# Two cached key pages gathered after the query rows are kept, two gate loads issued ahead of a bias table

## The diff under test

In SyncE's program the issue of the first two `gr` loads (1 MB each) and of the bias table (514 KB) change places. In GpSimd's program a wait stands ahead of the gather of the third key page: it and the fourth are issued when ScalarE has written the query rows (`q_kept`). The work and the bytes are the same.

```diff
@@ -656,8 +656,8 @@
             load(sp, "qa", 4)
             load(sp, "qr")
             sp.wait_ge(kv_scaled, HA + HR + 1)
+            load(sp, "gr", 0, 2 * LOAD)
             const_load(sp, bias_dec[:], "bias_dec", past_in)
-            load(sp, "gr", 0, 2 * LOAD)
             sp.wait_ge(r_kept, 1)
             sp.dma_start(io["state_p"], state_row[:]).then_inc(rows_stored, 16)
             load(sp, "gr", 2 * LOAD)
@@ -2116,6 +2116,8 @@
 
             pool.wait_ge(index_set, 1)
             for g in range(4):
+                if g == 2:
+                    pool.wait_ge(q_kept, 1)
                 gather(io["cache_k"], key_page(g), k_in[g // 4], g)
             pool.wait_ge(scored, 1)
             for g in range(4, PAGES):
```

## The program it belongs to

```python
def split_inputs(x, w_in):
    qa, ka, va, qr, kr, vr, gr, ga, gb = jnp.split(x @ w_in, IN_OFFSETS, axis=-1)
...
    k_past = cache_k[l][page_table].reshape(n_dec, PAST_LEN, DA_HEADS, 2 * DA_HEAD_DIM)   # 8 pages of 128 keys
    v_past = cache_v[l][page_table].reshape(n_dec, PAST_LEN, DA_HEADS, DA_V_DIM)
    k_all = jnp.concatenate([k_past, ka.astype(k_past.dtype)], axis=1)
    v_all = jnp.concatenate([v_past, va.astype(v_past.dtype)], axis=1)
    oa = diff_post(diff_attention(qa, k_all, v_all, q_pos_s, k_pos_s, lam), da_subln_g[l], lam_init)
    s_new, o_r = retention_chunk(state_ret[l], qr, kr, vr)
    ob = ret_post(o_r, gr)
    xs = merge_sublayer(xs, oa, ob, ga, gb, w_branch_a[l], w_branch_b[l], w_out[l], ln_g[l, 1], ln_b[l, 1])
```

## The kernel as it stood

| | us |
|---|---|
| median of 3 runs | 781.2 (780.23 to 783.89) |
| profiled execution, span of its slowest core (core 0) | 779.2 |
| spans of the other seven cores in it | 773.2 to 777.3 |
| TensorE busy on core 0 | 741.0 (95%) |
| VectorE, ScalarE, GpSimd busy | 517.3, 403.4, 70.8 |
| DMA, mean over the span | 176 GB/s |

### Profiler output for the unedited kernel

How to read it: one execution, slowest core, us unless ns; L and a number is a source line. 1 busy time by engine, 2 the same in 40 slices (tenths; PEclk the granted TensorE clock), 3 DMA queues, 4 the chain that set the end, 5 groups by cost and what they waited for, 6 DMA issues and landing times.

```text
span 779.2 us, 13569 instructions; the slowest of 8 cores (773.2 to 779.2 us)
## 1 busy us (share of the span) xinstructions
PE 741.0 (95%) x5540; PEld 650.9 (84%) x5540; DVE 517.3 (66%) x722; ACT 403.4 (52%) x623; POOL 70.8 (9%) x52
## 2 busy tenths in 40 slices
PE   6999999999999999999999998899999999899995
PEld 6999999999999999999899985568899755566653
DVE  4768888888883333332776465664533889899995
ACT  4446566556552321121644444654453886688873
POOL 0000000000000000000444564120100000000000
PEclk9999999999999999999999999899999999999998
DMA  8313322223332843331433649975595999899960
GB/s 243 147 56 109 109 101 82 91 107 109 109 109 62 270 157 109 109 109 55 146 107 110 75 142 293 340 264 176 158 262 181 296 339 336 298 325 334 342 240 14
DMA packets 26958, 136.76 MB, mean 176 GB/s; under 512 B 5120, under 2 KB 6656, under 8 KB 12876
## 3 DMA queue, kind: packets, MB, share of 16 engines
q1 hardware_dynamic: 23728, 125.66, 48.6%
q0 software_dynamic: 2592, 9.18, 4.0%
q10 hardware_dynamic: 576, 1.05, 0.5%
HBM read 134.45 MB, written 1.43 MB: 174 GB/s over the span
## 4 chain that ended last, share of the span: by engine, by line
PE 79%; DVE 10%; DMA 4%; ACT 4%; issue 2%; SPq 1%; ACTq 0%; DVEq 0%
PE ps L457 29%; PE ps L480 19%; PE ps L1649 18%; PE ps L1827 4%; DVE w_lo L413 3%; DMA w_raw<-in_gr 2%; DMA w_raw<-in_down 2%; PE ps L1847 1%; PE ps L1850 1%; ACT w_hi L410 1%; DVE prod L1221 1%; DVE prod L1208 1%; SPq L640 1%; DMA xT<-in_x 1%; PE ps L1808 1%
## 5 line engine op out<-in xcount | busy, mean ns | idle before, releaser
L413 DVE TENSOR_TENSOR w_lo<-w_raw,w_hi 128x1024 fp32r<-128x1024 f32 x116 | 143.2, 1249 | 116.3 <-ACT w_hi L410 116.0
L410 ACT CAST w_hi<-w_raw 128x1024 fp32r<-128x1024 f32 x116 | 120.5, 1048 | 149.2 <-PE ps L457 97.4
L386 DVE TENSOR_TENSOR a_lo<-w_raw,a_hi 128x512 fp32r<-128x512 f32 x108 | 73.3, 689 | 22.1 <-ACT a_hi L383 20.4
L1649 PE MATMUL ps<-xh,a_hi 128*128 128x258 f32 x288 | 82.2, 285 | 3.8 <-ACT u_kept L768 3.8
L413 DVE TENSOR_TENSOR w_lo<-w_late,w_hi 128x1024 fp32r<-128x1024 f32 x66 | 78.8, 1221 | 7.3 <-ACT w_hi L410 7.1
L1649 PE MATMUL ps<-xl,a_hi 128*128 128x258 f32 x288 | 81.0, 284 | 0.5 <-ACT u_kept L773 0.5
L1649 PE MATMUL ps<-xh,a_lo 128*128 128x258 f32 x288 | 81.3, 282 | 0.0
L1649 PE MATMUL ps<-t_lo_x,a_hi 128*128 128x258 f32 x288 | 81.2, 282 | 0.0
L383 ACT CAST a_hi<-w_raw 128x512 fp32r<-128x512 f32 x108 | 65.7, 619 | 28.5 <-DVE w_raw L1141 11.1
L410 ACT CAST w_hi<-w_late 128x1024 fp32r<-128x1024 f32 x66 | 68.3, 1049 | 14.8 <-PE ps L480 12.1
L457 PE MATMUL ps<-hh,w_hi 128*128 128x258 f32 x352 | 71.3, 284 | 1.8 <-DVE w_lo L413 1.2
(11 more groups left out here) (335 smaller groups left out, 1638.3 us busy)
## 6 DMA issues: line engine op xcount, KB each, us to landing
w_raw<-in_up SPq DMA_DIRECT2D x29, 1024.0 KB, 6.1
w_raw<-in_down SPq DMA_DIRECT2D x15, 1024.0 KB, 6.6
w_late<-in_up SPq DMA_DIRECT2D x13, 1024.0 KB, 10.7
w_late<-in_down SPq DMA_DIRECT2D x8, 1024.0 KB, 12.0
xT<-in_x SPq DMA_DIRECT2D x16, 258.0 KB, 9.8
w_raw<-in_ka SPq DMA_DIRECT2D x4, 1024.0 KB, 4.8
w_raw<-in_qa SPq DMA_DIRECT2D x4, 1024.0 KB, 5.7
w_raw<-in_gr SPq DMA_DIRECT2D x4, 1024.0 KB, 13.0
```

Of the source, the lines that this page charges most:

```text
L386: nc.vector.tensor_tensor(low, src, high.bitcast(F32), ALU.subtract).then_inc(*((lo_split, FIRST["down1"] - 2 * HEAD) if end else (op_lo, 1)))
L410: nc.scalar.copy(high, raw).then_inc(hi_split, 1)
L413: nc.vector.tensor_tensor(low, raw, high.bitcast(F32), ALU.subtract).then_inc(lo_split, 1)
L1649: mm = nc.tensor.matmul(ps[:, bank, 0:HALF], w[:, k], m[:, k], start=start and k == 0 and pas == 0, stop=k == KD // 2 - 1 and pas == 2, sk ...
```

## On the chip

The edit hardly moved the run time (+0.19%).

The changed kernel takes 783.0 us (median; 780.96 the lowest), the kernel before on the same chip 781.2 us. The ratio is 1.0019, with a 95% interval of 1.0011 to 1.0027: slower by some 1.5 us, little but clear of the noise. The ratio goes by fast executions alone, the medians by all. Forecast were 778.3 us and a range that ended at 782.5.

A forecast was written before the change was run, and what follows sets the result against it. The prediction took transfers to bound the kernel where the change acts. It summed 7 us won, about 4 given back at the key pages, 3 left, to 778.3 us, between 774.5 and 782.5.

The forecast's parts named there:

- The first wait goes: Second query load and first gate load: moving 1.5 MB from ahead of them, 4 to 5 us of transfer, ends both waits.
- those 7 us: TensorE on core 0: 4.6 us idle between 475 and 490 plus some 2.5 us of low clock could come back.
- the next limit: Last key page: TensorE on core 0 can come forward there by only about 2 us, perhaps 4.
- 2.5 us for a granted clock of 0.50: Core 0 after the idle time between 475 and 490: the clock at 0.50 for 5 us costs some 2.5 us more.
- The landing of the last page: Lands on core 5 at 506.8 us, set by the sum of the bytes, which stays; core 0 reads at 508.91.
- Seven won and four given back: Whole sum: 7 us of TensorE's time won, about 4 given back at the key pages, 3 left.
- a change within 0.5%: Whole kernel: the time stays within 0.5% of before, chance 0.57.
- The rival that it named: Third and fourth pages land late, push back the last four; TensorE idles, 4 us lost, 785 us; slower by over 0.5%: 0.07.

## Afterwards

### Why the prediction was wrong

**The main cause.** The wait for the first gate load was removed, and TensorE ran into the next one, which was longer: for the third gate load, through the order in which the engines split the loads. Times here are counted from the start of the state product (`state_vals` times `state_keys`, L1772), as means of the eight cores. The first gate load landed at 6.3 us (on the five cores where it can be read) instead of 12.1, and TensorE came to the first head's weights at 13.8 us instead of 18.7; but the third gate load landed at 20.3 instead of 19.7. TensorE was idle 4.8 to 6.6 us in one piece at the second head's weights, and its clock was at 0.50 for 8.1 us instead of 3.4. Up to the mixing of the prompt's rows that makes 7.5 us idle and 3.0 us lost at the low clock, where it was 6.1 and 1.4; the stretch is 46.6 us long instead of 44.0, and the kernel took 783.0 instead of 781.2 us. No bytes were added: counted from 12 us ahead of the state product, the DMA engines, which are full from about 470 to 505 us, have moved 13.56 MB 32 us behind it in the kernel before and 13.62 MB in the changed one. Right behind this wait stands a second limit that also moved the wrong way: the last key page landed at 34.8 us instead of 32.9. TensorE began with the last four pages at 36.4 us instead of 33.7, so this page did not hold the changed kernel up; but before, TensorE had been there at 33.7, so with this landing it could not have read them sooner than before, whatever the waits ahead.

**The first wait goes: right.** The prediction said that 1.5 MB taken from ahead of the second query load and the first gate load would end both waits, and it did. (Ahead of the query load stood the pages alone: the bias table was issued 0.3 us behind that load, and with the exchange of the issues alone TensorE still waited up to 1.7 us for it.) The first gate load landed 5.8 us sooner (12.1 to 6.3 us after the start of the state product), and TensorE's idle time between 475 and 490 us on core 0 fell from 4.6 to 0.02 us.

**Where those 7 us go: the step that failed.** The prediction took the last key page as the next limit, at which TensorE could still come 2 to 4 us forward, and put the wait for every load before it at nothing. The third gate load stood there. It is multiplied only behind four gate pieces and more, which looked like slack. But ScalarE and VectorE work in the order of their programs, and there its split stands ahead of small operations that TensorE wants at once (VectorE's program; the comments are added):

```python
            coefficients(1)
            upto_gate(0)
            upto_gate(1)          # splits both pieces of the third gate load
            for h in range(4):
                aT_low(h)         # TensorE waits for this at the next head's weights
```

So core 0 lost 5.6 us at the second head's weights (the eight cores were idle 4.8 to 6.6 us between 488 and 500 us). In the kernel before the wait for the first load had held TensorE back until the third load was there or nearly so: four cores did not wait at the second head's weights, the others 0.3 to 1.5 us. With the change, the third load was issued 3.1 us sooner on core 0 (482.0 to 478.9) and landed 2.0 us sooner (494.3 to 492.3), 1.6 us of which is that this core's state product began sooner; TensorE came to the first head's weights 9.1 us sooner (494.9 to 485.8), of which again 1.6 us are that shift.

**The low clock comes back: the prediction gave it up too early.** It counted 2.5 us for a granted clock of 0.50 as won. The clock fell again at the new wait, and for longer: on the mean of the cores 8.1 us at 0.50 between 470 and 520 us, 3.4 us before. In time lost that is 3.0 us and 1.4 us, more than half of the 2.65 us by which the stretch grew. The two levels are 1.2 and 2.4 GHz. The Trainium skill, "TensorE: Matmul & The Clock Gate", section "What's actually happening", describes it so: the array's clock is held back when it idles and released by activity; the trace agrees, with 1.00 while TensorE was busy up to 490 us on core 0 and a mean of 0.57 between 495 and 500, at the end of the wait. Yet keeping the clock up wins nothing against the kernel before: with extra matmuls in the wait the granted clock stayed at 1.00 there, TensorE came to the last key page before it had landed and waited 1.1 to 2.6 us for it, and the kernel took 1.0016 times the time before (1.0002 to 1.0031).

**The landing of the last page: right as a limit, wrong in its size and direction.** The prediction said that the sum of the bytes sets it and that it stays, with perhaps 2 us sooner to be had if the last four gathers got a larger share. The sum stays; the order in which it is carried does not, and the gathers got a smaller share. At 24 us behind the start of the state product 4.37 MB had come by the gather queue and 6.52 MB by the weight queue; with the change 3.85 and 7.06 MB. Half a megabyte of pages had changed places with half a megabyte of weights, at some 330 GB/s 1.6 us, and the last page landed 1.9 us later. The stretch of time in which they did is 16 to 20 us: the gathers moved 0.95 MB there before and 0.46 after, the weights 0.36 and 0.86. What had changed is when the fourth gate load was issued, at 10.9 us instead of 15.6. It is issued once the first gate load, whose buffer it takes, has been split, and that was now sooner. With the exchange of the issues alone it was issued at 12.4 us and the last page landed at 35.4, with the wait ahead of the third page alone at 12.6 and 34.6. That the earlier loads delay the page fits all three, but no run held this load back by itself. Between 8 and 24 us of the changed kernel, while both queues had work, the gathers moved 0.46 to 0.55 MB in 4 us and the weights 0.69 to 0.87. The Trainium skill, "DMA: Bandwidth & Descriptors", section "Queues, rings and completion order", says that each DMA engine goes round the queues that have work, a packet at a time; these shares fit two queues served in turn, and they are not equal halves.

**That these are limits in a row was shown by taking them away.** Without the gather of the last four pages (their scores taken from the first four) the changed kernel took 0.9994 times the time before. With the split of the third load behind the first head's weights it took 1.0039 times: TensorE was at the first pages 8 us sooner and then waited, on core 0, 3.1 us for the third load, now at the third head's weights, and 4.7 us for the last page. With both it took 0.9961 times (0.9943 to 0.9980), with the clock at 1.00 up to the mixing, and the stretch was 39.4 us long instead of 44.0. So most of the time that the prediction counted as won was there to be had, and the two limits behind claimed all of it.

**Each half of the change.** The wait ahead of the third page alone gave 1.0009 (1.0000 to 1.0019), the exchange of the issues alone 1.0048 (1.0022 to 1.0074). No half holds a hidden gain. Whether the exchange alone is dearer than the two together (1.0019, 1.0011 to 1.0027) is not settled, as the intervals overlap; its stretch is 46.1 us long, 2.1 us over before, and on six cores TensorE waited 0.9 to 1.8 us for the last page in it as well.

**The forecast time.** Seven won and four given back made 3 us of gain. The seven were read from core 0; on the mean of the cores idle time and low clock up to the last pages came to 4.2 + 1.4 = 5.6 us, and in the changed kernel to 5.7 + 3.0 = 8.7. So all of it was given back and 3 us more. That a change within 0.5% was thought likeliest came true, but because two large terms nearly cancel, and not by the terms of the sum. The rival that it named, the third and fourth page late at TensorE, did not occur: TensorE did not wait for the first four pages in the changed kernel. The last four landed later, as that rival said, by 1.9 us, but that was not what TensorE waited for.

### What to carry to other kernels

In a stretch where the DMA engines are full, moving a transfer forward moves another back: before counting a removed wait, list every load that is waited for up to the end of the full stretch, and ask when each would be there if the compute engines came earlier by the amount to be won. When a load is needed is set by the first in-order engine that touches it and by what stands behind it in that engine's program, not by the matmul that uses it. If two late transfers stand in a row, an experiment on one of them can show nothing; take both away once before calling either harmless.

### What the runs showed of the hardware that was not expected

One idle time in one piece went with more low clock than about the same in several, as a mean of the cores between 470 and 525 us. In the changed kernel TensorE was idle 7.5 us, 5.6 of it in one piece, and the clock was at 0.50 for 8.1 us. With the exchange of the issues alone it was idle 7.6 us, in waits of up to 4.8 us, and the clock was low for 4.7; in the kernel before 6.1 us, in waits of up to 3.1 us, and 3.4. Single cores scatter: after waits of 1.5 and 3.1 us core 0 of the kernel before had 6.8 us of low clock, cores 4 and 5, whose waits were of 2.2 us at most, none.

Between a gather queue and a weight queue that both had work, the gathers got about 0.5 MB of 1.3 MB in 4 us, 38%, over 16 us of the changed kernel. It is no fixed share: in the kernel before they got 0.95 of 1.31 MB between 16 and 20 us, when the fourth gate load had only just been issued. And a gather of 512 KB, which took 5.3 to 6.5 us from issue to landing as the first of its group in the kernel before, took 19.4 to 21.4 us as the last of four in the changed kernel, beside weight loads.
